# Fused hybrid layer with experts: order of the first loads, and half of a subtraction on GpSimd

### Which function is being tuned?

```python
D_MODEL = 1024; SEQ = 256; GM_HEADS = 8; N_EXPERTS = 32
c_act = jax.nn.silu(c)
mod = c_act @ w_ada[l] + b_ada[l]               # 1024 x 6144
sh1, sc1, gt1, sh2, sc2, gt2 = [m[:, None, :] for m in jnp.split(mod, 6, axis=-1)]
h = rms_norm(x, g_norm1[l]) * (1.0 + sc1) + sh1
z = h @ w_in[l] + b_in[l]                       # 1024 x 5376
uv = jax.nn.gelu(z[..., OFF_U:OFF_Q], approximate=False)
ya = gmlp_spatial(uv[..., :GM_WIDTH], uv[..., GM_WIDTH:], ln_v_g[l], ln_v_b[l],
                  w_spatial[l], b_spatial[l])
...
merged = gate_a * (ya @ w_o_a[l]) + gate_b * (yb @ w_o_b[l])
x = x + gt1 * (merged @ w_out[l])
h2 = rms_norm(x, g_norm2[l]) * (1.0 + sc2) + sh2
y2 = moe_ffn(h2.reshape(b * s, d), w_router[l], b_router[l], w_gate_up[l],
             b_gate_up[l], w_down[l], b_down[l]).reshape(b, s, d)
x = x + gt2 * y2
```

### What does the change do?

The pairs are gone: parts 0 to 3 of w_ada are four loads, into the slot of their own (part 0) and the three slots of the ring (parts 1 to 3), and each is multiplied as parts 4 and later are. SyncE issues them after the five condition loads (g_norm1 and the first part of b_ada) have landed. The small operands go from GpSimd's queue to SyncE's, behind the load and the bias of item 0 and ahead of part 4 and of items 1 and 2. For all items ahead of ob1, GpSimd makes chunks 4 to 7 of the subtraction and VectorE chunks 0 to 3. The modulated tile 0 is written by VectorE instead of ScalarE, and the cast of item 0 comes behind the split of tile 0, its subtraction behind the split of tile 1. The transposes of w_spatial are made after part 4 instead of after part 6, and ScalarE's copies of them after the first half of v.

```diff
--- before.py
+++ after.py
@@ -55,7 +55,7 @@
           "next_ready", "now_ready", "out_ready", "p_norm", "part_out", "pool_steps", "prod_ready",
           "rope_ready", "rows_made", "s_done", "sel_ready", "selg_ready", "sig_done", "sig_ready",
           "slot_gate_ready", "slots_ready", "ssq_ready", "std_ready", "table_ready", "trig_ready", "u_gelu",
-          "u_ready", "v_gelu", "var_ready", "vec_steps", "vn_ready", "vp_ready", "w_lower_dve", 
+          "u_ready", "v_gelu", "var_ready", "vec_steps", "vn_ready", "vp_ready", "w_lower_dve", "w_lower_pool",
           "w_upper_ready", "ws_masked", "x2_ready", "xe_ready", "xg_done", "xn_ready", "xt_done", "xT_ready",
           "y_out", "y_ready", "yaT_parts", "ybT_parts")
 
@@ -81,10 +81,11 @@
     def ring_slot(name):
 
         if name.startswith("ada"):
-            s, nth = RING, int(name[3:]) - 3
+            j = int(name[3:])
+            s, nth = (j - 1, 1) if 1 <= j <= RING else (RING, max(1, j - 2))
         else:
             i = names.index(name)
-            s, nth = i % RING, i // RING + 1
+            s, nth = i % RING, i // RING + 2
         return s, 16 * nth
 
 
@@ -138,7 +139,6 @@
 
         def columns(buf):
             return buf.rearrange("p a (b n) -> p (a b) n", n=COLS)
-        pair = [gate_up[1 - i][:, 0:4, :].rearrange("p a (b n) -> p (a b) n", n=2 * COLS) for i in range(2)]
         ring = [columns(gate_up[1][:, 2 * i:2 * i + 2, :]) for i in range(RING)] + [columns(gate_up[0][:, 6:8, :])]
 
         w_upper = [columns(gate_up_r[0][:, 2 * i:2 * i + 2, :]) for i in range(2)]
@@ -280,7 +280,6 @@
         x_in, cond_in, gmlp_in, attn_in, route_in = (sem(n) for n in ("x_in", "cond_in", "gmlp_in", "attn_in", "route_in"))
         c_in, b_ada_in, ln_in, g2_in, gf_in, bd_in, stored = (sem(n) for n in ("c_in", "b_ada_in", "ln_in", "g2_in", "gf_in", "bd_in", "stored"))
         exp_bias_in = sem("exp_bias_in")
-        pair_in = [sem(f"pair_in{i}") for i in range(4)]
         ring_in = [sem(f"ring_in{i}") for i in range(RING + 1)]
         bias_in = [sem(f"bias_in{i}") for i in range(2)]
         z_full = [sem(f"z_full{i}") for i in range(NZ + 2)]
@@ -338,6 +337,8 @@
         def t_done(ins, name):
             ins.then_inc(t_free[t_use(name)[0]], 1)
 
+        shared = [i for i in range(len(dense)) if i < names.index("ob1")]
+
         def lower(eng, i, chunks):
 
             cols = dense[i][1].shape[1]
@@ -398,12 +399,7 @@
         def _(sp):
             sp.dma_start(c_col, c[0].rearrange("(k p) -> p k", p=P)).then_inc(c_in, 16)
             sp.dma_start(x_sb[:, :, :], x[0].rearrange("(t p) d -> p t d", p=P)).then_inc(x_in, 16)
-            for i in range(2):
-                for a in range(2):
-                    chunks = slice(4 * a, 4 * a + 4)
-                    sp.dma_start(pair[i][:, chunks, :],
-                                 w_ada[0, :, 2 * i * COLS:(2 * i + 2) * COLS].rearrange("(k p) n -> p k n", p=P)[:, chunks, :])\
-                      .then_inc(pair_in[2 * i + a], 16)
+            sp.wait_ge(cond_in, 80)
 
             def load(name, w, used=None):
                 if used:
@@ -422,12 +418,26 @@
                     cols = dense[i][2].shape[1]
                     sp.dma_start(bias_ring[:, i % 2, 0:cols],
                                  dense[i][2].to_broadcast([P, cols])).then_inc(bias_in[i % 2], 16)
+            for j in range(4):
+                load_ada(j)
             load(*dense[0][:2], "ada1")
-            load_ada(4)
             load_bias(0)
-            load(*dense[1][:2], "ada1")
+
+            sp.dma_start(ws, w_spatial[0].rearrange("h i j -> i h j")).then_inc(gmlp_in, 16)
+            sp.dma_start(bs, b_spatial[0].rearrange("h i -> i h")).then_inc(gmlp_in, 16)
+            sp.dma_start(pos_i[:, :], positions[0].rearrange("(t p) -> p t", p=P)).then_inc(attn_in, 16)
+            for hh in range(2):
+                for r in range(2):
+                    sp.dma_start(sk[hh * CH:(hh + 1) * CH, r, :],
+                                  sinks[0:1, :].rearrange("a (g m) -> a m g", m=4)[:, 2 * hh + r, :].to_broadcast([CH, 4]))\
+                       .then_inc(attn_in, 16)
+            sp.dma_start(wr, w_router[0].rearrange("(k p) e -> p k e", p=P)).then_inc(route_in, 16)
+            sp.dma_start(br, b_router[0:1, :].to_broadcast([P, E])).then_inc(route_in, 16)
+            load_b_ada(sp, 4, 12, b_ada_in)
+            load_ada(4, "ada0")
+            load(*dense[1][:2], "ada2")
             load_bias(1)
-            load(*dense[2][:2])
+            load(*dense[2][:2], "ada3")
             for i in range(len(dense) - RING):
                 if 5 + i < 12:
                     load_ada(5 + i, f"ada{4 + i}")
@@ -516,21 +526,12 @@
             pool.affine_select(out=row_sel, in_=row_sel, compare_op=ALU.not_equal, fill=1.0, base=0,
                                pattern=[[-QR, NQT], [0, P]], channel_multiplier=1).then_inc(ev("consts"), 1)
 
-            pool.wait_ge(ev("w_upper_ready"), 2)
-            load_b_ada(pool, 4, 12, b_ada_in)
-            pool.dma_start(ws, w_spatial[0].rearrange("h i j -> i h j")).then_inc(gmlp_in, 16)
-            pool.dma_start(bs, b_spatial[0].rearrange("h i -> i h")).then_inc(gmlp_in, 16)
-            pool.dma_start(pos_i[:, :], positions[0].rearrange("(t p) -> p t", p=P)).then_inc(attn_in, 16)
-            for hh in range(2):
-                for r in range(2):
-                    pool.dma_start(sk[hh * CH:(hh + 1) * CH, r, :],
-                                   sinks[0:1, :].rearrange("a (g m) -> a m g", m=4)[:, 2 * hh + r, :].to_broadcast([CH, 4]))\
-                        .then_inc(attn_in, 16)
-            pool.dma_start(wr, w_router[0].rearrange("(k p) e -> p k e", p=P)).then_inc(route_in, 16)
-            pool.dma_start(br, b_router[0:1, :].to_broadcast([P, E])).then_inc(route_in, 16)
-
             pool.wait_ge(gmlp_in, 32)
             pool.memset(ws[0:CH, :, CH:P], 0.0).then_inc(ev("ws_masked"), 1)
+
+            for i in shared:
+                pool.wait_ge(ev("w_upper_ready"), i + 1)
+                lower(pool, i, slice(KC // 2, KC)).then_inc(ev("w_lower_pool"), 1)
 
             pool.wait_ge(ev("h2_ready"), TILES)
             pool.iota(iota_q, pattern=[[0, NG], [1, BM]], base=0, channel_multiplier=0,
@@ -585,15 +586,14 @@
                 part_copy(j)
 
             act.wait_ge(ev("mod_col_ready"), 2)
-            for t in range(TILES):
-                for h in range(2):
-                    name = f"xT{t}{h}"
-                    bank = z_wait(act, name)
-                    for i in range(4):
-                        k = 4 * h + i
-                        last = act.activation(hT[:, k, t * P:(t + 1) * P], bank[:, i * P:(i + 1) * P], ACT.Identity,
-                                              bias=mod_col[:, 0, k:k + 1], scale=mul1[:, k:k + 1])
-                    z_done(last, name)
+            for h in range(2):
+                name = f"xT1{h}"
+                bank = z_wait(act, name)
+                for i in range(4):
+                    k = 4 * h + i
+                    last = act.activation(hT[:, k, P:2 * P], bank[:, i * P:(i + 1) * P], ACT.Identity,
+                                          bias=mod_col[:, 0, k:k + 1], scale=mul1[:, k:k + 1])
+                z_done(last, name)
 
             for t in range(TILES):
                 z_wait(act, f"xT{t}1")
@@ -606,6 +606,12 @@
                     act.activation(v_buf[:, t, j * COLS:(j + 1) * COLS], v_buf[:, t, j * COLS:(j + 1) * COLS],
                                    ACT.Gelu).then_inc(ev("v_gelu"), 1)
                 part_copy(4 + j)
+                if j == 0:
+
+                    for h in range(2):
+                        bank = t_wait(act, f"ws{h}")
+                        t_done(act.activation(wsT[:, 4 * h:4 * h + 4, :].rearrange("p h n -> p (h n)"), bank[:, :], ACT.Copy),
+                               f"ws{h}")
             act.wait_ge(ev("var_ready"), 2)
             act.activation(rstd, var, ACT.Sqrt).then_inc(ev("std_ready"), 1)
             for j in range(2):
@@ -614,12 +620,6 @@
                     act.activation(u_buf[:, t, j * COLS:(j + 1) * COLS], u_buf[:, t, j * COLS:(j + 1) * COLS],
                                    ACT.Gelu).then_inc(ev("u_gelu"), 1)
                 part_copy(6 + j)
-                if j == 0:
-
-                    for h in range(2):
-                        bank = t_wait(act, f"ws{h}")
-                        t_done(act.activation(wsT[:, 4 * h:4 * h + 4, :].rearrange("p h n -> p (h n)"), bank[:, :], ACT.Copy),
-                               f"ws{h}")
 
             act.wait_ge(ev("angle_ready"), 1)
             act.activation(sin, ang, ACT.Sin).then_inc(ev("trig_ready"), 1)
@@ -775,7 +775,7 @@
 
             def w_parts_lower(i):
                 dve.wait_ge(ev("w_upper_ready"), i + 1)
-                lower(dve, i, slice(0, KC)).then_inc(ev("w_lower_dve"), 1)
```

(35 more changed lines are left out.)

### Where does the old version spend its time?

The page is one execution under the profiler, slowest core; times in us unless marked ns, Lnnn a source line. Parts: engine busy times, 40 slices in busy tenths (PEclk is TensorE's granted clock), DMA queues, the critical chain, the costliest instruction groups (busy, mean ns, idle before and its releaser), DMA issues.

```text
span 1312.5 us, 25611 instructions
## 1 busy us (share of the span) xinstructions
PE 1076.9 (82%) x10210; PEld 495.3 (38%) x10211; DVE 427.8 (33%) x1017; ACT 205.3 (16%) x384; POOL 15.0 (1%) x40
## 2 busy tenths in 40 slices
PE   4779999987996677675999999899666789876976
PEld 1557677863441123111344434343111234311412
DVE  1757787974321112111232323222111122211212
ACT  2221133042120001000112111111000011100102
POOL 0300000000000000000000000000000000000000
PEclk9889999996998879778899999999777689977979
DMA  9986964688999999999979999849999996999992
GB/s 347 331 264 228 359 234 175 201 341 344 416 417 417 417 417 418 416 417 415 411 296 417 416 416 416 366 174 417 418 417 416 416 416 266 416 417 416 416 416 85
DMA packets 106366, 473.18 MB, mean 361 GB/s; under 512 B 9472, under 2 KB 11408, under 8 KB 73392
## 3 DMA queue, kind: packets, MB, share of 16 engines
q1 hardware_dynamic: 103120, 467.83, 88.7%
q10 hardware_dynamic: 2560, 3.02, 0.8%
q0 software_dynamic: 608, 1.21, 0.8%
HBM read 470.98 MB, written 1.05 MB: 360 GB/s over the span
## 4 chain that ended last, share of the span: by engine, by line
PE 41%; DMA 34%; SPq 18%; issue 3%; ACT 2%; DVE 2%; ACTq 0%; DVEq 0%
PE bank L1637 13%; DMA gate_up<-in_w_gate_up_dram 13%; PE acc L1266 12%; DMA gate_up<-in_w_down_dram 10%; SPq L369 9%; SPq L375 8%; PE bank L1672 6%; DMA gate_up<-in_w_ada_dram 4%; DMA down<-in_w_gate_up_dram 4%; DMA down<-in_w_down_dram 2%; PE acc L1602 2%; PE bank L1584 2%; DMA room<-in_w_gate_up_dram 1%; PE bank L1288 1%; ACT mod L740 1%
## 5 line engine op out<-in xcount | busy, mean ns | idle before, releaser
L1637 PE MATMUL bank<-gate_up,mod 128*32 128x512 f32 x2544 | 360.4, 689 | 105.1 <-DMA gate_up<-in_w_gate_up_dram 87.1
L1637 PEld LDWEIGHTS bank<-gate_up,mod 128*32 128x32 f32 x2544 | 75.6, 116 | 328.8 <-DMA gate_up<-in_w_gate_up_dram 194.4
L1672 PE MATMUL bank<-gate_up,mod 128*32 128x256 f32 x2528 | 151.4, 385 | 25.2 <-DMA gate_up<-in_w_down_dram 21.8
L1200 DVE TENSOR_SCALAR front<-bank 128x256 f32<-128x256 f32 x50 | 21.2, 425 | 425.4 <-PE bank L1637 425.4
L1266 PE MATMUL acc<-gate_up_r 128*128 128x512 f32 (+1 forms) x544 | 135.7, 394 | 6.3 <-DVE down_r L790 6.3
L737 ACT ACTIVATE front<-front 128x256 f32<-128x256 f32 x50 | 20.8, 416 | 756.9 <-DVE front L1200 756.9
L1266 PEld LDWEIGHTS acc<-gate_up_r 128*128 128x128 f32 x544 | 99.9, 191 | 34.1 <-issue 7.7
L1672 PEld LDWEIGHTS bank<-gate_up,mod 128*32 128x32 f32 x2528 | 76.3, 110 | 88.8 <-DMA gate_up<-in_w_down_dram 32.0
L1216 DVE TENSOR_TENSOR mod<-bank,mod 128x256 f32<-128x256 f32 x50 | 21.2, 425 | 240.5 <-PE bank L1672 240.5
L1637 PE MATMUL bank<-down,mod 128*32 128x512 f32 x416 | 57.1, 658 | 20.7 <-DMA down<-in_w_gate_up_dram 18.2
L344 DVE TENSOR_TENSOR gate_up_r<-gate_up,gate_up_r 128x4096 fp32r<-128x4096 f32 (+1 forms) x17 | 73.1, 4300 | 0.6
(11 more groups left out here) (278 smaller groups left out, 768.6 us busy)
## 6 DMA issues: line engine op xcount, KB each, us to landing
gate_up<-in_w_gate_up_dram SPq DMA_DIRECT2D x186, 1024.0 KB, 20.5
gate_up<-in_w_down_dram SPq DMA_DIRECT2D x96, 1024.0 KB, 25.7
down<-in_w_gate_up_dram SPq DMA_DIRECT2D x46, 1024.0 KB, 21.1
gate_up<-in_w_ada_dram SPq DMA_DIRECT2D x12, 2048.0 KB, 11.1
down<-in_w_down_dram SPq DMA_DIRECT2D x22, 1024.0 KB, 23.9
gate_up<-in_w_in_dram SPq DMA_DIRECT2D x10, 2048.0 KB, 14.1
x_sb<-in_w_gate_up_dram SPq DMA_DIRECT2D x12, 1024.0 KB, 20.9
room<-in_w_gate_up_dram SPq DMA_DIRECT2D x12, 1024.0 KB, 22.2
```

What stands on the lines that cost most here:

```text
L1637: last = pe.matmul(banks[4][q * BM:(q + 1) * BM, :], xT[:, k % KG, k // KG, :], w[:, :, q * HW:(q + 1) * HW], start=(k == 0), stop=(k == K ...
L1672: last = pe.matmul(banks[7][q * BM:(q + 1) * BM, 0:HW], hidT[:, k % KG, k // KG, :], in_groups(w[:, k % 2, :])[:, q], start=(k == 0), stop ...
```

### What were the times without the change?

| | before |
|---|---|
| median of 3 runs | 1311.78 us (1311.64 to 1314.28) |
| the profiled execution | 1314.28 us, span 1312.5 us |
| TensorE matmul busy | 1076.9 us (82%) |
| VectorE busy | 427.8 us (33%) |
| ScalarE busy | 205.3 us (16%) |
| GpSimd busy | 15.0 us (1%) |
| DMA | 473.18 MB, mean 361 GB/s |
| mean granted TensorE clock | 0.898 |

### What did the forecast say?

TensorE, busy almost without a gap from 80 to about 277 us, was taken to pass any shift on whole. v1 at 62.5 us plus 11.5 and 1.9 us put u0 3.7 us earlier: 1308 us, range 1301.5 to 1313 us.

### Did it help?

The kernel now needs 0.64% more time.

| | before | after |
|---|---|---|
| median | 1311.71 us (1311.62 to 1314.28, 4 runs) | 1320.72 us (1318.2 to 1322.27, 4 runs) |
| ratio | | 1.0064, 95% interval 1.0048 to 1.0081 |
| the profiled execution | 1314.28 us, span 1312.5 us | 1321.36 us, span 1319.2 us |
| VectorE busy | 427.8 us | 431.1 us |
| GpSimd busy | 15.0 us | 93.2 us |

The kernel became slower by about 8.4 us (0.64% of 1311.7). The ratio is taken over all executions of each kernel, 22 of them of the kernel after; the two medians in the table, of four each, differ by 9.0 us. The prediction was 1308 us, faster.

What follows compares the result with a forecast made beforehand.

Steps and rivals of the forecast that it cites:

- The sum: Start of u0: v1 from about 62.5 us, plus 11.5 us and part 5's 1.9 us, gives about 76 against 79.66 us.
- The gap in front of part 5 goes away: Ahead of part 5 of w_ada: TensorE's 7.53 us idle for its weights disappears, as the small loads are paid earlier.
- v1 lands near 60 us and starts near 62.5 us: Second dense item: weights land near 60 instead of 50 us, a 2.29 us cast follows, the start is 6 us later.
- From v1 to u0 in 13.4 us: Between v1 and u0: v1 takes 11.5 us, part 5 without a wait 1.9 us at the full clock.
- The start gets 2 us later, and the later wait for v1 swallows it: Kernel start: condition loads first and tile 0 ahead of v0's cast cost about 2 us, hidden by the wait for v1.
- GpSimd's half saves VectorE 2.2 us each, mostly off the path: Subtractions of the dense items: GpSimd's half saves VectorE 2.2 us of 4.42 us, mostly off the path.
- A shift at 80 us reaches the end whole: Behind 80 us: TensorE is busy almost without a gap to about 277 us, then experts, so a shift stays whole.
- The strongest way to the other side: Ahead of v1: small loads take 15 us, GpSimd's half comes late; u0 near 83 us, 1315 us; slower overall had 0.13.

### Why was the prediction wrong?

It forecast 1308 us, 3.7 us faster; the kernel became 8.4 us slower. The sum put the first matmul of u0, the third dense item, at about 76 us, against 79.6 us before; it came at 86.1 us. Two terms of the sum failed. The start of v1, the second dense item, was forecast at 62.5 us and came at 69.45 us: the small loads on SyncE's queue were priced as lost bandwidth of the DMA engines, but they hold SyncE for 22.8 us before it can issue v1's weights, and the later start of the whole queue, taken as hidden, adds to that. And the step from v1 to u0 took 16.7 us instead of 13.4 us. The small loads alone already bring u0 to 82.3 us, 6.3 of the 10.1 us that the sum missed. The third failed step lies behind u0: the half of each subtraction on GpSimd was taken as a saving off the path, and it costs.

Against the kernel before there is no single cause of the loss. Three parts of the change each made the dense stage longer, and together they make its end 6.64 us later (first transpose of h2 at 301.65 us instead of 295.01 us): the small loads on SyncE's queue 2.25 us, the new start (four single loads of w_ada behind the condition loads, and VectorE's new order) 2.24 us, GpSimd's halves of the subtractions 2.15 us. These are steps between kernels that each had one part more, each read from one profiled execution. Put on in another order, GpSimd's halves cost 2.07 us and the start 2.32 us, so the two don't depend on each other by more than 0.1 us. By the times of whole runs, the small loads alone gave a ratio of 1.0003 (0.999 to 1.0016), with GpSimd's halves 1.003 (1.0017 to 1.0043), with the start instead 1.0035 (1.002 to 1.0049), and all three 1.0064 (1.0048 to 1.0081). So by the middle values nearly all of the measured loss comes from the start and from GpSimd's halves; the small loads, from which the gain was to come, brought none. The intervals are 3.4 to 4.3 us wide from end to end, so the times alone don't fix how large each share is.

Point by point:

- **"The gap in front of part 5 goes away": right.** Before, TensorE waited 7.53 us for the weights of part 5 of w_ada. After, no wait stands there.
- **"v1 lands near 60 us and starts near 62.5 us": wrong in size.** With the small loads alone it starts at 66.55 us, in the whole change at 69.45 us. The prediction priced the small packets as lost bandwidth of the DMA engines, 9 us. What holds v1 back is that SyncE has to issue them first: with the small loads put back on GpSimd and the rest of the change kept, v1 started at 66.41 us right behind part 4, without a wait (and the wait for part 5 was back, 4.55 us). With the small loads alone SyncE issued nothing but small loads from 25.22 to 49.69 us. The DMA engines had other work until 36 us; in the three stretches of 4 us behind that they moved 106, 180 and 8 GB/s, the last at a share of 0.09. A load of 128 KB of b_ada took SyncE 1.85 us to issue, where GpSimd had taken 0.59 us. Such a time on SyncE holds more than the size of the load: one load of the bias of an item took SyncE between 0.34 and 8.93 us in the kernel before, and the first four loads of b_ada, of 64 KB each, took ScalarE 0.45 to 0.67 us at its start. How much of the 1.85 us is the load's own and how much the state of the queue isn't shown.
- **"From v1 to u0 in 13.4 us": wrong in size.** It took 16.7 us (69.45 to 86.11 us). After its wait TensorE ran at the lower of its two clocks again: the granted clock was 0.50 from 68 to 72 us and 0.72 from 72 to 76 us, and the first eight matmuls of v1 took 3.75 us, where the same eight took 2.14 us before, at a granted clock of 1.00. The sum had kept the full clock behind a wait that it had itself forecast. A wait of 0.61 us for GpSimd's half came on top.
- **"The start gets 2 us later, and the later wait for v1 swallows it": wrong.** The first dense matmul came 5.7 us later (46.63 instead of 40.91 us): 3.2 us are there at the transposes of the modulation (37.94 instead of 34.72 us), the rest comes with VectorE's new order. The wait for v1 swallows what delays TensorE or VectorE: with GpSimd's halves on top of the small loads the first matmul came 4.3 us later, and v1 started level. It did not swallow what delays the queue. The wait for the condition loads held part 0 of w_ada back from 1.91 us to 8.37 us. Without that wait, and nothing else changed, v1 started 1.96 us earlier and the dense stage ended 1.79 us earlier (its ratio, 1.0048 with 1.003 to 1.0065, is not separated from 1.0064 by the times). In that kernel the single loads, with rows of 2 KB, also ran slower than the pairs with rows of 4 KB in the kernel before, 384 against 404 GB/s from 10 to 28 us, both issued from 1.91 us on.
- **"GpSimd's half saves VectorE 2.2 us each, mostly off the path": wrong in sign.** With GpSimd's halves put on top of the small loads, and nothing else changed, VectorE's busy time went from 427.5 to 428.4 us, though it had handed over some 29 us of work (in the whole change, with 2.64 us of ScalarE's work taken over, from 427.8 to 431.1 us). A subtraction of 1.23 us took 5.47 us beside GpSimd's, a subtraction of 128x16 that had taken 0.17 us took 3.09 us, a cast of 1.22 us took 5.63 us. The last two lie in the chain of rope and the attention scores between 152 and 181 us, for which TensorE then waited 1.2 us. The Trainium skill, page "SBUF — State Buffer", section "Who interferes with whom", says that VectorE and GpSimd share one pair of ports as an exclusive lock, that a VectorE instruction with two SBUF inputs or in a two-port mode contends for it, and that whichever issues first holds it for the whole instruction. The traces agree: with VectorE's half going first (2.29 us) GpSimd's took 6.70 us, with VectorE blocked meanwhile 4.49 us; and two VectorE additions that read one input from PSUM took 1.28 us together beside GpSimd's (from 71.55 us), as much as before. Which engine came first can't be read from the starts of the records: the subtraction of 1.23 us that took 5.97 us beside GpSimd's 4.49 us has a record that starts 0.40 us ahead of GpSimd's.
- **"A shift at 80 us reaches the end whole": roughly right.** The whole change is 6.5 us behind at u0, 6.6 us behind at the end of the dense stage and 5.15 us behind at the first matmul of the experts.
- **The strongest way to the other side** was that the small loads take 15 us in front of v1 and GpSimd's half of its subtraction comes late as well, with u0 at 83 us and 1315 us. It had two of the right suspects, but neither the start nor the blocking of VectorE by GpSimd, and stopped some 6 us short.

What stays open: of the loss of 8.4 us, 6.64 us are seen at the end of the dense stage, and 5.15 us are left when the experts start. From there to the end the profiled executions took 992.9 us before and 994.5 us after, and between 990.9 us and 995.9 us in the other kernels, without a pattern. Another 0.4 us lies outside what the profile spans: the time of an execution is 2.1 to 2.5 us longer than the core's span in every kernel with the new start, and 1.7 to 1.8 us longer in the three others. Neither was traced to a cause. That the small loads alone cost 2.25 us is read from one execution of each kernel; this is just above the end of the interval of their measured time (2.1 us), while the 1.43 us left at the first matmul of the experts is within it. Whether a later place in SyncE's queue would make the small loads cheap is open too: the kernel that had them behind u0 also held up GpSimd's first half, and TensorE with it for 16.23 us.

### What carries over to other kernels?

A queue has an issuing engine, and its time is a resource of its own: before small loads are put in front of large ones, sum their issue times, and don't take them as free because they hold few bytes. A later wait hides a delay of the engine that waits, but not a delay of the queue that it waits for. An engine that shares a port with VectorE doesn't add its speed to VectorE's: here the two halves of a subtraction took 6.7 us together, where VectorE alone took 4.42 us for the whole. Price a shared elementwise job as the sum of both halves, and look at what short operations of VectorE it would block.

### What did the runs show of the hardware?

- The same thirteen small loads were 608 packets on GpSimd's queue. On SyncE's they added 5,712 (from 103,120 to 108,832 with the small loads alone). The Trainium skill, page "DMA: Bandwidth & Descriptors", section "Issuing engine by pattern", recommends SyncE for simple loads as generally the faster; for these short ones the measurement went the other way, with 0.59 us to issue a load of 128 KB of b_ada on GpSimd and 1.85 us on SyncE, and 5.2 against 7.6 us from issue to landing (medians of four, the kernel before and the one with the small loads alone).
- GpSimd's subtraction of 128x2048 took 4.49 us with VectorE blocked, VectorE's own takes 2.29 us. The Trainium skill, page "GPSIMD Engine Reference", section "Elementwise — side-by-side cycle accounting", gives 4497 ns and 2293 ns for an addition of 2048 fp32 elements on GpSimd and on VectorE; the traces agree. The line of the group in the page of the kernel after (busy us, mean ns) shows what it came to in company:

```profile
L345 POOL TENSOR_TENSOR gate_up_r<-gate_up,gate_up_r 128x2048 fp32r<-128x2048 f32 (+1 forms) x14 | 88.8, 6341 | 116.4 <-DVE gate_up_r L766 116.4
```

- An engine's busy time in a profile holds the time in which it is blocked at a port. VectorE's stayed at 33% of the span while it handed over some 29 us of work: 14 halves of subtractions, thirteen of them a saving of 2.13 us each (4.42 us whole, 2.29 us for the half) and one, of a narrower item, of about 1.1 us.
